# Layer 0, block 0: two x tiles ahead of the rotary tables, a conditioning load and two squares moved back

### What does this kernel compute?

```python
shift, scale, gate = adaln(c[:, None, :], w_ada, b_ada)      # silu(c) @ w + b, in three parts
h = rms_norm(x, norm_g) * (1 + scale) + shift                # the same for the context tokens
u = h @ w_in
a_val, a_gate = u[..., :A_WIDTH], u[..., A_WIDTH:AB_Q_OFF]   # conv branch: a_val * sigmoid(a_gate)
q, k, v, z = ...                                             # attention branch and its gate
q = axial_rope(rms_norm(q, qn_g))
k = axial_rope(rms_norm(k, kn_g))
```

### Which lines change?

- SyncE: tiles 6 and 7 are issued right behind tiles 4 and 5, ahead of the wait for W0 and of the two tables.
- POOL: the first conditioning load is issued behind the rstd of tile 7 instead of ahead of that of tile 4.
- ScalarE: in the setup the squares of tiles 4 and 5 stand behind the copies of tiles 0 to 3, not between them. In block 0 the square of tile t + 1 stands behind the sigmoid and the copy of its group, where before that of tile t + 2 stood between them, and the square of tile 9 stands at the end of the four groups, ahead of the table load. The other blocks are as before.

```diff
     def pool_setup(pool):
...
         for t in range(4):
             pool_rstd(pool, t, t)
-        pool_row_load(pool, 0)
         pool_rstd(pool, 4, 4)
...
     def act_setup(act):
...
         for t in range(4):
-            if t >= 2:
-                act_square0(act, t + 2)
             act_ht(act, t, t)
+        act_square0(act, 4)
+        act_square0(act, 5)
...
     def pool_l0(pool):
...
                 if b >= 1 and t == 4 * b + 6:
                     pool_row_load(pool, 2 * b - 1)
+                if t == 7:
+                    pool_row_load(pool, 0)
...
     def sp_l0(sp):
         sp_x0(sp, 4)
         sp_x0(sp, 5)
+        sp_x0(sp, 6)
+        sp_x0(sp, 7)
         sp.wait_ge(d_w0, w0_at['conv'])
         sp.dma_start(out=COS, in_=rope_d[0]).then_inc(d_rope, 16)
         sp.dma_start(out=SIN, in_=rope_d[1]).then_inc(d_rope, 16)
-        sp_x0(sp, 6)
-        sp_x0(sp, 7)
         sp_row_bias(sp, 0)
...
     def act_l0(act):
...
                 t = 4 * b + 4 + cc
-                if t + 2 < NT:
+                if b > 0 and t + 2 < NT:
                     act_square0(act, t + 2)
                 if cc >= 1 and t - 1 < NT:
                     act_ht(act, t - 1, t - 1)
+                if b == 0 and cc >= 1:
+                    act_square0(act, t + 1)
                 if cc == 3 and t < NT:
                     act_ht(act, t, t)
+            if b == 0:
+                act_square0(act, 9)
             act.preload_act_table_set('natural_log_exp_and_others')
```

### What does the profiler show before the change?

One profiled execution on the slowest core, in us unless ns is written; L12 is line 12 of the kernel. 1 busy time (PEld: TensorE's weight loads), 2 busy tenths in 40 slices (PEclk: granted clock), 3 DMA queues, 4 the chain that ended last, 5 costly groups with the idle time before them and its releaser, 6 DMA issues.

```text
span 1133.3 us, 20270 instructions; the slowest of 8 cores (1114.9 to 1133.3 us)
## 1 busy us (share of the span) xinstructions
PE 978.1 (86%) x6820; PEld 396.8 (35%) x6820; DVE 652.2 (58%) x993; ACT 688.0 (61%) x903; POOL 106.6 (9%) x167
## 2 busy tenths in 40 slices
PE   4669998789899998999988977989899999988873
PEld 1224444433233332333434443433343333323331
DVE  1438786655342443425878885543314878776677
ACT  2238764589899998999665632312136776764422
POOL 4021010000000000000010121000000100001222
PEclk9879999989899998999999897999899999989997
DMA  9993752681121111430223346221420404044656
GB/s 176 172 241 75 140 92 40 95 142 48 31 50 40 50 40 42 83 112 26 88 94 112 112 131 148 93 29 16 68 28 1 55 3 66 2 93 71 141 123 223
DMA packets 58337, 96.20 MB, mean 85 GB/s; under 512 B 17399, under 2 KB 39383, under 8 KB 57853
## 3 DMA queue, kind: packets, MB, share of 16 engines
q0 software_dynamic: 39376, 38.47, 23.9%
q1 hardware_dynamic: 18862, 56.43, 15.2%
HBM read 100.53 MB, written 16.81 MB: 104 GB/s over the span
## 4 chain that ended last, share of the span: by engine, by line
PE 54%; DVE 14%; ACT 10%; issue 10%; DMA 9%; DVEq 1%; another core or an unknown queue 1%; ACTq 0%; POOL 0%; SPq 0%; POOLq 0%
PE PS L1649 6%; PE PS L780 6%; ACT ARENA L853 5%; PE PS L795 5%; DMA YT<-w_ada 4%; PE PS L1016 4%; PE PS L807 3%; PE PS L1626 3%; PE PS L1549 3%; PE PS L1310 2%; PE PS L1033 2%; PE PS L824 2%; PE PS L1661 2%; PE PS L1681 2%; PE PS L607 2%
## 5 line engine op out<-in xcount | busy, mean ns | idle before, releaser
L853 ACT ACTIVATE ARENA<-PS 128x1024 bf16<-128x1024 f32 x292 | 274.3, 1048 | 13.3 <-PE PS L780 12.0
L1743 ACT ACTIVATE ARENA<-PS 128x1024 bf16<-128x1024 f32 (+1 forms) x112 | 108.2, 994 | 64.5 <-PE PS L1661 64.4
L780 PE MATMUL PS<-ARENA 64*128 64x512 bf16 x576 | 115.5, 394 | 11.3 <-ACT ARENA L853 7.5
L1649 PE MATMUL PS<-HT,W 128*128 128x512 bf16 (+1 forms) x416 | 95.9, 377 | 0.3 <-ACT ARENA L1721 0.2
L795 PE MATMUL PS<-ARENA 128*64 128x512 bf16 x584 | 93.8, 401 | 0.4 <-ACT ARENA L853 0.4
L1033 PE MATMUL PS<-ARENA,YT 128*128 128x512 bf16 x288 | 72.1, 406 | 8.6 <-DVE ARENA L1209 7.1
L780 PEld LDWEIGHTS PS<-ARENA 64*128 64x128 bf16 x576 | 32.0, 93 | 121.1 <-issue 121.1
L1016 PE MATMUL PS<-HT,W 128*128 128x512 bf16 (+1 forms) x320 | 67.2, 364 | 7.7 <-ACT ARENA L1130 7.7
L890 DVE TENSOR_SCALAR YT<-PS,VT 128x512 bf16<-128x512 f32 (+1 forms) x20 | 13.9, 696 | 101.5 <-PE PS L824 101.5
L1549 PE MATMUL PS<-W,YT 128*128 128x512 bf16 x256 | 60.6, 395 | 6.7 <-DVE YT L1794 4.7
L1681 PE MATMUL PS<-ARENA 128*64 128x512 bf16 (+3 forms) x288 | 50.5, 350 | 15.0 <-DVE ARENA L1805 15.0
(11 more groups left out here) (222 smaller groups left out, 1570.5 us busy)
## 6 DMA issues: line engine op xcount, KB each, us to landing
YT<-w_ada POOLq DMA_DIRECT2D x12, 1024.0 KB, 13.3
XTB<-x SPq DMA_DIRECT2D x16, 512.0 KB, 7.4
xs<-ARENA SPq DMA_DIRECT2D x16, 512.0 KB, 2.9
W<-w_in POOLq DMA_DIRECT2D x6, 1024.0 KB, 30.6
out<-ARENA SPq DMA_DIRECT2D x12, 512.0 KB, 5.7
ARENA<-ARENA SPq DMA_DIRECT2D x64, 82.7 KB, 2.1
ARENA<-x SPq DMA_DIRECT2D x10, 512.0 KB, 6.3
ARENA<-ARENA SPq DMA_DIRECT2D x64, 65.8 KB, 2.0
```

The lines of the kernel that those rows point to most:

```text
L780: m = pe.matmul(to, k, QT[64 * h:64 * (h + 1), p, b * 512:(b + 1) * 512], start=True, stop=True)
L853: act.activation(PTs[n % NPT], PSt[n % 2][:, :].rearrange("p (a n) -> p a n", a=2), AF.Exp, scale=0.125).then_inc(at_e, 1)
L1649: m = pe.matmul(bank(6 + f % 2)[:, 0:tn], Wn[:, k, w0:w0 + 128], HT[:, k, t0:t0 + tn], start=(k == 0), stop=(k == KC - 1))
L1743: act.activation(PT[n % 3][:, :, 0:used], PSt[n % 2][:, :].rearrange("p (h q) -> p h q", h=2)[:, :, 0:used], AF.Exp).then_inc(ne_a, 1)
```

### How long did it take before?

| what | value |
|---|---|
| time of the kernel, median of 3 runs | 1130.09 us |
| the profiled execution | 1135.19 us |
| its span, first to last instruction, slowest core (core 3) | 1133.3 us |
| spans of the 8 cores | 1114.9 to 1133.3 us |
| TensorE busy | 978.1 us, 86% |
| ScalarE busy | 688.0 us, 61% |
| VectorE busy | 652.2 us, 58% |
| POOL busy | 106.6 us, 9% |
| moved by DMA | 96.20 MB, mean 85 GB/s |

### What did the forecast say?

It took ScalarE's wait for tile 6, queued behind the rotary tables, as the bound: 9.6 + 1.5 - 1.25 = 9.9 us clean, 5.4 left once W1 bounds, so 1130.09 - 5.4 = 1124.7 us; range 1118.5 to 1128.5.

### Did it help?

The edit hardly moved the run time (-0.4%).

The changed kernel takes 1125.5 us, the median of 5 runs (1124.42 to 1127.67); the kernel before takes 1130.09, the median of 5. The ratio is 0.996, with a 95% interval of 0.9943 to 0.9978: 4.6 us faster. The forecast was 1124.7, a ratio of 0.9952, which lies in both intervals.

A forecast was written before the change was run, and what follows sets the result against it.

The forecast's parts named there:

- The stall and its cause: Block 0: ScalarE's 12.0 us wait for tile 6, queued behind the rotary tables, goes; gate product of group 2 9.6 us sooner.
- Start of block 0: Copy of tile 2 no longer waits for tile 4; tile 3's transposes and TensorE's first product 1.1 us sooner.
- The clean sum: Block 0 gain before W1's limit: 9.6 stall + 1.5 faster products - 1.25 square of tile 9 = 9.9 us.
- W1 as the next bound: Query weights land at 84.4, wanted at 79.3; TensorE waits, second shuffle at 89.1, 5.4 us of 9.9 remain.
- From there VectorE's chain paces the block as it did: Block 0 from the second rotary shuffle on: VectorE sets the pace, so the 5.4 us gained there carry over.
- Key and value weights: Issued just before W1; landing slips from near 61 to 72 to 73, wanted at 77.4: cover 4 us, no loss.
- two whole tables and one or two tiles more pass ahead of them: Key and value weights' delay: two tiles 2.8 us, two tables 6.8 us, and one or two tiles more may pass first.
- 0.0068 for every software packet: DMA queue price: 440 software packets in 3 us with little beside them, 0.0068 us each; 640 Fourier packets 4.4 us.
- The first conditioning load: Moved behind the rstd of tile 7, lands at 95.8, wanted at 99.5: cover 3.7 us, cost nothing.
- Rival D: Slower: first conditioning load lands late, at 115.3, total 1140.5; decides from a landing at 107 on; chance 0.05.
- The total: Whole kernel: the 5.4 us carry over to the span, 1130.09 - 5.4 = 1124.7 us at the median.

The follow-up runs named there:

- e4: Kernel before with only SyncE's part: tiles 6 and 7 issued ahead of the tables, squares and conditioning load as before; ratio to the kernel before 0.9945.
- e8: Kernel before with only ScalarE's part: squares behind copies and sigmoids, tiles 6 and 7 still behind the tables; ratio to the kernel before 0.9984.
- e2: Changed kernel, but only block 0's columns of the two rotary tables loaded at first, the rest once W1 is there; ratio to the kernel before 0.9885.
- e10: Changed kernel with the rotary tables split (block 0's columns first, the rest after W1), measured a second time; ratio to the kernel before 0.9913.
- e5: The changed kernel again, with no edit, in a second measurement; ratio to the kernel before 0.9931.
- e1: Changed kernel, but SyncE waits for W1 before it issues x tile 10 (and so 11); ratio to the kernel before 0.990.
- e7: Changed kernel, but the Fourier constants (640 small packets) are issued ahead of W1 in POOL's queue; ratio to the kernel before 0.9973.

### Why was the prediction right, and where it was not?

**The stall and its cause: right.** The tables ahead of tiles 6 and 7 were the cause; the tiles took 10.8 us from a place 9 us earlier, and the wait is gone on every core.

**Start of block 0: right.** TensorE's first product came 3.75 us behind VectorE's end of tile 3 before (59.86 against 56.11) and 57.65 - (53.68 + 1.23) = 2.74 behind it now: 1.0 us, 1.1 forecast. e4, with the squares in the old order, has 3.8 us there as the mean of the cores, e8, with the new, 2.9. That core 3 gained 2.2 in all (57.65 against 59.86) is luck for 1.2 of it, as VectorE ended tile 3 sooner; as the mean of the cores the first product comes 0.7 and 0.2 us sooner in the two profiles. VectorE's row of the changed kernel:

```profile
53.68 1.23 DVE L323 TENSOR_TENSOR YT<-ARENA,GATE 128x1024 bf16<-128x1024 f32 x1 [0.17 <-DVE ARENA L317]
```

**The clean sum: right in size.** 9.9 us were forecast; e2 and e10, which take W1 out of the way, show 9.2 and 10.5 at the second shuffle. In e10 1.1 of it is an earlier first product of block 0, which is no part of it.

**W1 as the next bound: right**, in place and nearly in size. Forecast: landing 84.4, a wait of 5.1 us, 3.4 us for the first eight products, second shuffle at 89.1 on core 3. Measured: 83.4, 5.1, 3.37, 88.4. That the wait agrees to 0.1 us is luck, as W1 landed 1.0 sooner and was wanted 0.8 sooner; over the cores the wait is 2.2 to 7.9 us (mean 5.1) in this profile and 0.0 to 5.3 (mean 3.3) in that of e5. e1 and e2 show that the tiles and the tables delay it, e7 that each us of its landing costs one.

**"From there VectorE's chain paces the block as it did": wrong.** The forecast took 5.4 us from the second shuffle, where VectorE had been late before, and carried them to the end. By its own numbers TensorE ended the first query product at 92.15 before (90.26 + 1.89) and was to end it at 87.8: 4.4. Of the mean 5.1 us at the second shuffle 4.0 were left at the first conditioning product. Between W1's first use and that product lay 14.7 us before and 16.2 in the changed kernel: the 1.5 us of TensorE's slow start. At the second shuffle only 0.4 of it shows (4.6 us behind W1's first use, 4.2 before), as VectorE was late there anyway; further on TensorE and ScalarE, not VectorE, end last, and it shows in full. On core 3 it is 12.8 us from the end of that product to the conditioning product in both kernels (92.15 to 104.92, 86.96 to 99.72). 1.1 us of the forecast were lost by it; at attention's start (5.4) and in the mean span (4.9) this can't be seen any more, which may be chance.

**Key and value weights: cover right, size right on half of the cores.** On core 3 they landed at 7.75 + 59.1 = 66.9, forecast 72 to 73; on cores 0, 1, 4 and 5 at 71.5 to 74.0, on the others at 65.4 to 68.1. The step that failed on core 3 is that two whole tables and one or two tiles more pass ahead of them. In 59:62 that core's tiles 6 and 7 were through and its tables hardly begun, and the weights' small packets ran almost alone; on core 4 the tiles still alternated with them (two rows each, core 3 first):

```profile
q0 software_dynamic: 709, 0.39, 107.5%
q1 hardware_dynamic: 37, 0.14, 13.4%
...
q1 hardware_dynamic: 199, 0.76, 74.7%
q0 software_dynamic: 201, 0.13, 33.8%
```

The 709 packets of 0.55 KB took 3 / 709 = 0.0042 us each, where the prediction has 0.0068 for every software packet. That term failed in e7's 4.4 us for 640 packets of the Fourier constants.

**The first conditioning load: right that it costs nothing.** It landed at 73.09 + 19.6 = 92.7 and was wanted at 99.7; 95.8 was forecast: W1 landed 1.0 us sooner, and the same 640 packets were put at 4.4 us where e7 measures 2.6. Rival D never came near its point.

**The total:** 5.4 us forecast, 4.6 (2.5 to 6.4) measured, and 7.8 (5.0 to 10.5) in e5. That the first lies within 0.8 us of the forecast is closer than the measurement can tell.

### What carries over to other kernels?

When a transfer is moved forward in one DMA queue, ask what in the other queue it passes and what that is the next to wait for: here a 12 us stall gave way to a 5 us one, since the next weights had been landing in the stall's shadow. Count packets, not bytes: a queue of small packets beside one of large packets gets few bytes, and loading only what the next block needs of a wide table brought 2.7 to 5.3 us more at the second shuffle than the reordering alone. A square, a copy or a load that waits for data belongs behind what others wait for in an in-order stream, or the stall moves on to the next tile, as in e4.

### What did the runs show of the hardware that was not expected?

While both queues have work, their packets alternate almost one for one whatever their size (98 and 99, 156 and 154, 210 and 214 in 3 us). The sums above give an estimated price per packet of the other queue of 0.0074 us at 2 KB, 0.011 at 4 KB and 0.026 at 9.2 KB, over the 16 engines together. A software packet of 1 KB took 0.0068 us in 80:83 of the kernel before, with 24 hardware packets beside, and 0.0062 in its 47:50 with none (484 in 3 us); one of 0.55 KB took 0.0042. After 5.08 us without a product TensorE's next eight took 3.37 us, nearly all at the lower clock, 1.2 GHz; the view of core 3 by stretch (start and end, length, busy times, granted clock, DMA share, GB/s) has 0.56 for 84:87 and full speed, 2.4 GHz, in 87:91:

```profile
84.00:87.00 3.00, 3.00 (x9) 1.10 (x8) 0.70 (x2) 0.00 (x0) 0.00 (x0) 0.56 1.13 195
87.00:91.00 4.00, 3.95 (x18) 1.49 (x16) 2.55 (x5) 3.85 (x7) 0.00 (x0) 1.00 0.98 201
```

What stays open: the remaining 1.3 us of W1's earlier landing in e2, and why the interval from the first conditioning product to attention varies from 124 to 131 us between cores in both kernels. A part of that is TensorE's waits for the later conditioning loads, none on some cores and up to 5.5 us on core 2 of the changed kernel (105 to 226 us):

```profile
PE PS L471 <- DMA YT<-w_ada: 5.5, 2, 3.3
```
